# A three-block network on one Trainium2 core: the first two blocks of each product behind a norm taken together, unit by unit

**Profiler page.** The page is one execution under the profiler, slowest core; times in us unless marked ns, Lnnn a source line. Parts: engine busy times, 40 slices in busy tenths (PEclk is TensorE's granted clock), DMA queues, the critical chain, the costliest instruction groups (busy, mean ns, idle before and its releaser), DMA issues.

```text
span 2331.2 us, 38672 instructions
## 1 busy us (share of the span) xinstructions
PE 2185.6 (94%) x15049; PEld 2045.4 (88%) x15049; DVE 1756.1 (75%) x2381; ACT 932.8 (40%) x1480; POOL 53.3 (2%) x66
## 2 busy tenths in 40 slices
PE   2389999999999999999999999799999999999997
PEld 2389997889999878899999997699999999988886
DVE  6889998797899987878867857778885656554554
ACT  2155414325643053354454432255544444443443
POOL 0000000000000000032000000000000000000000
PEclk9599999999999999999999999899999999999999
DMA  9989955896998477969949984357876555565563
GB/s 330 351 277 347 303 154 185 277 322 201 316 349 255 127 260 254 310 176 298 365 125 321 361 294 152 97 180 264 273 260 174 184 182 180 182 216 188 188 192 126
DMA packets 390348, 559.29 MB, mean 240 GB/s; under 512 B 25543, under 2 KB 316943, under 8 KB 389724
## 3 DMA queue, kind: packets, MB, share of 16 engines
q1 hardware_dynamic: 386304, 550.70, 71.6%
q0 software_dynamic: 1456, 4.28, 0.8%
q10 hardware_dynamic: 2476, 2.82, 0.4%
HBM read 555.57 MB, written 2.18 MB: 239 GB/s over the span
## 4 chain that ended last, share of the span: by engine, by line
PE 79%; DVE 8%; DMA 6%; ACT 3%; issue 3%; SPq 0%; ACTq 0%; POOL 0%; DVEq 0%; POOLq 0%
PE gemm L1620 75%; DMA w_raw<-in_w_in 3%; DMA ada_first<-in_ada_w 2%; DVE w_lo L1105 2%; ACT w_hi L752 1%; PE stat L1642 1%; DVE ada_even L1073 1%; DMA w_raw<-in_w_out 1%; DVE ada_odd L1073 1%; PE bankO L1697 1%; DVE ada_acc L1092 0%; PE bankS L1805 0%; PE bankS L1804 0%; DVE scr L1145 0%; PE bankO L1894 0%
## 5 line engine op out<-in xcount | busy, mean ns | idle before, releaser
L1105 DVE TENSOR_TENSOR w_lo<-w_raw,w_hi 128x1024 fp32r<-128x1024 f32 x556 | 674.5, 1226 | 385.0 <-ACT w_hi L752 382.9
L1620 PE MATMUL gemm<-h_hi,w_hi 128*128 128x256 f32 (+2 forms) x3056 | 871.5, 285 | 23.7 <-DVE h_lo L1150 19.0
L1620 PE MATMUL gemm<-h_lo,w_hi 128*128 128x256 f32 (+2 forms) x3056 | 868.2, 284 | 0.0
L1620 PE MATMUL gemm<-h_hi,w_lo 128*128 128x256 f32 (+2 forms) x3056 | 868.1, 284 | 0.0
L752 ACT ACTIVATE w_hi<-w_raw 128x1024 fp32r<-128x1024 f32 x556 | 570.1, 1040 | 621.5 <-PE gemm L1620 474.0
L1620 PEld LDWEIGHTS gemm<-h_hi,w_hi 128*128 128x128 f32 (+2 forms) x3056 | 587.0, 192 | 25.8 <-issue 21.6
L1620 PEld LDWEIGHTS gemm<-h_lo,w_hi 128*128 128x128 f32 (+2 forms) x3056 | 587.1, 192 | 0.5
L1620 PEld LDWEIGHTS gemm<-h_hi,w_lo 128*128 128x128 f32 (+2 forms) x3056 | 586.7, 192 | 0.3
L1073 DVE SCALAR_TENSOR_TENSOR ada_even<-ada_raw,c_act,ada_even 128x1024 f32<-128x1024 f32 x160 | 204.9, 1280 | 5.6 <-DMA ada_raw<-in_w_ada 2.1
L1300 DVE SCALAR_TENSOR_TENSOR conv<-u_pad,dwT,conv 128x256 f32<-128x256 f32 x480 | 192.6, 488 | 0.1
L1073 DVE SCALAR_TENSOR_TENSOR ada_odd<-ada_raw,c_act,ada_odd 128x1024 f32<-128x1024 f32 x128 | 163.9, 1280 | 4.9 <-DMA ada_raw<-in_ada_w 2.2
(11 more groups left out here) (321 smaller groups left out, 2635.3 us busy)
## 6 DMA issues: line engine op xcount, KB each, us to landing
w_raw<-in_w_in SPq DMA_DIRECT2D x264, 512.0 KB, 5.4
w_raw<-in_w_up SPq DMA_DIRECT2D x176, 512.0 KB, 3.5
ada_raw<-in_ada_w SPq DMA_DIRECT2D x160, 512.0 KB, 7.4
ada_raw<-in_w_ada SPq DMA_DIRECT2D x160, 512.0 KB, 4.9
w_raw<-in_w_out SPq DMA_DIRECT2D x96, 512.0 KB, 6.6
w_raw<-in_w_down SPq DMA_DIRECT2D x88, 512.0 KB, 4.3
ada_first<-in_ada_w SPq DMA_DIRECT2D x32, 512.0 KB, 8.8
ada_late<-in_w_ada SPq DMA_DIRECT2D x32, 512.0 KB, 5.2
```

The costliest lines, as they stand in the source:

```text
L1105: dve.tensor_tensor(w_lo[:, fixed % PARTS, 0:sz], w_raw[:, fixed % RAW, 0:sz], w_hi[:, fixed % PARTS, 0:sz].bitcast(F32), ALU.subtract).th ...
L1620: last = pe.matmul(half(g, k, q), left, right, start=(kt == 0 and j == 0), stop=(u == len(g.units) - 1 and t == nk - 1 and j == len(parts) ...
```

**Timings so far.**

| what | value |
| --- | --- |
| time, median of 3 runs (lowest to highest) | 2334.72 us (2334.61 to 2335.0) |
| span of the profiled execution | 2331.2 us |
| mean granted TensorE clock of that execution | 0.978 |
| PE busy | 2185.6 us, 94% |
| DVE busy | 1756.1 us, 75% |
| ACT busy | 932.8 us, 40% |
| `w_lo` split of a whole unit on DVE, mean of one | 1226 ns |
| `w_hi` split of a whole unit on ACT, mean of one | 1040 ns |
| piece of modulation (`ada_even`, `ada_odd`) on DVE, mean of one | 1280 ns |
| mean DMA rate | 240 GB/s |

**Reference program.**

```python
for l in range(DEPTH):                      # first block, 2 layers
    h = rms_norm(x, norm_g[l]) * (1.0 + scale) + shift
    z = h @ w_in[l]                         # latents, k_rope, gates, conv inputs
    ...
    x = x + gate * y
h = modulate(rms_norm_2(x, g_norm1[l]), sh1, sc1)      # second block
qa, ka, va, oa, gates, qb, kb, vb = jnp.split(h @ w_in[l], IN_SPLITS, axis=-1)
...
h = modulate(rms_norm_2(x, g_norm2[l]), sh2, sc2)
x = x + ga2[:, None, :] * conv_glu(h, w_up[l], conv_w[l], conv_b[l], w_down[l])
```

**Patch.** The product behind each norm is cut in two products: its first two blocks are a "paired" product (`lat`, `qb`, `up0`), and the rest follows as before (`latb`, `qb2`, `upa`). In a paired product the units alternate: unit 0 of block 0, unit 0 of block 1, unit 1 of block 0, and so on, eight steps in all, and all of them go tile by tile. The first four steps are split before the norm. The splits of the last four, together with the modulation pieces that belong beside them, stand in the loops over the tiles of h, ahead of tiles 8, 10, 12 and 14. The read-out of both blocks stands with the splits of the product that follows. In the first network the copies into `h_full` move to the units beside the second half.

```diff
+LATER_UNITS = {8: 0, 10: 1, 12: 2, 14: 3}
...
+        self.paired = paired
...
+    def steps(self, k):
+
+
+        if not self.paired:
+            return [(k, k0, nk) for k0, nk in self.units]
+        half = len(self.units) // 2
+        return [(b, k0, nk) for k0, nk in self.units[k * half:(k + 1) * half] for b in range(2)]
+
+    def last_unit(self, i, k):
+
+        if self.paired:
+            return self.u0 + len(self.units) * 2 - 2 + k
+        return self.unit(i, k, len(self.units) - 1)[0]
...
-            G["lat", l] = product("lat", wi, 3, CB, full, 3, "a", h_hi, h_lo, plain(0), ada=(2 + 3 * l, 0, 1))
+            G["lat", l] = product("lat", wi, 2, CB, full, 2, "a", h_hi, h_lo, plain(0), ada=(2 + 3 * l, 0, 1), paired=True)
+            G["latb", l] = product("latb", wi, 1, CB, full, 1, "a", h_hi, h_lo, plain(2 * CB), ada=(2 + 3 * l, 8, 1))
             G["krope", l] = product("krope", wi, 1, ROPE, full, 1, "s", h_hi, h_lo, plain(O_ROPE), ada=(2 + 3 * l, 12, 1))
...
-        G["qb"] = product("qb", w2, 4, CB, full, 2, "a", h_hi, h_lo, plain(O_QB))
+        G["qb"] = product("qb", w2, 2, CB, full, 2, "a", h_hi, h_lo, plain(O_QB), paired=True)
+        G["qb2"] = product("qb2", w2, 2, CB, full, 2, "a", h_hi, h_lo, plain(O_QB + 2 * CB))
         G["kb"] = product("kb", w2, 4, CB, full, 2, "a", h_hi, h_lo, plain(O_QB + DC), ada=(8, 0, 1))
...
-        G["upa"] = product("upa", a["w_up_2"][0], 2 * UP_FIRST, CB, full, 2, "a", h_hi, h_lo,
-                           lambda i, k, B: i * CB + (1 - k) * DFF, ada=(11, 0, 0.5), early=True)
+        G["up0"] = product("up0", a["w_up_2"][0], 2, CB, full, 2, "a", h_hi, h_lo,
+                           lambda i, k, B: (1 - k) * DFF, ada=(11, 0, 0.5), early=True, paired=True)
+        G["upa"] = product("upa", a["w_up_2"][0], 2 * UP_FIRST - 2, CB, full, 2, "a", h_hi, h_lo,
+                           lambda i, k, B: CB + i * CB + (1 - k) * DFF, ada=(11, 4, 0.5), early=True)
...
             follower = after[id(g)]
+            if g.paired:
+                prep(follower, 0, 0, (g, 0, 1), beside, lambda: finish(0, 0))
+                finish(0, 1)
+                return
...
-                for u, (k0, nk) in enumerate(g.units):
+                for u, (b, k0, nk) in enumerate(g.steps(k)):
                     n, fixed = g.unit(i, k, u)
                     if fixed >= RAW:
                         sp.wait_ge(w_used, n - RAW + 1)
                     src = g.weights.rearrange("(k p) n -> p k n", p=P)[
-                        :, k0:k0 + nk, bass.ds(g.col(i, k, g.body), g.cols)]
+                        :, k0:k0 + nk, bass.ds(g.col(i, b, g.body), g.cols)]
                     dst = w_raw[:, fixed % RAW, 0:nk * g.cols].rearrange("p (k n) -> p k n", k=nk)
...
             for g in prods:
+                if g.paired:
+                    load(g, 0, 1, (g, 0, 0))
                 ahead(sp, g, load, none)
...
-            def prep(g, i, k, before=None, beside=None, done=None):
-
-                for u, (k0, nk) in enumerate(g.units):
+            def prep(g, i, k, before=None, beside=None, done=None, us=None):
+
+                for u, (_, k0, nk) in enumerate(g.steps(k)):
+                    if us is not None and u not in us:
+                        continue
                     n, fixed = g.unit(i, k, u)
                     if done is not None and u == min(len(g.units), PARTS) - 1 > 0:
                         done()
...
-            def norm(r, buf, shift):
+            def norm(r, buf, shift, g):
 
                 if r:
                     norm_root(r, buf)
                 if shift is not None:
                     for t in range(KT):
+                        if t in LATER_UNITS:
+                            prep(g, 0, 1, (g, 0, 0), us=(LATER_UNITS[t],))
                         act.wait_ge(t_ready, KT * r + t + 1)
                         act.activation(h_hi[:, t, :], buf[:, t, :], ACT.Identity,
                                        bias=mod[:, shift, t:t + 1]).then_inc(h_hi_ready, 1)
...
                 g = G["lat", l]
 
                 def full_copy(_, v, l=l):
-                    if v < KT // 2:
-                        for t in (2 * v, 2 * v + 1):
+                    if 4 <= v < 8:
+                        for t in range(4 * v - 16, 4 * v - 12):
                             ins = act.activation(h_full[:, t, :], scr[:, t, :], ACT.Identity, bias=mod[:, 3 * l, t:t + 1])
                         if v == KT // 2 - 1:
                             ins.then_inc(h_full_ready, 1)
 
                 halves(g, lambda i, k, q: lat[:, 2 * k + q, :], ACT.Copy, beside=full_copy)
-                wait_out(act, G["lat", l])
+                halves(G["latb", l], lambda i, k, q: lat[:, 4 + q, :], ACT.Copy)
+                wait_out(act, G["latb", l])
                 act.activation(lat_sq[:], lat[:], ACT.Square).then_inc(lat_squared, 1)
...
-            def prep(g, i, k, before=None, beside=None, done=None):
-
-
-                for u, (k0, nk) in enumerate(g.units):
+            def prep(g, i, k, before=None, beside=None, done=None, us=None):
+
+
+                for u, (_, k0, nk) in enumerate(g.steps(k)):
+                    if us is not None and u not in us:
...
+            def zero_for(g):
+
+                if g.ada[0] in ZEROED_POOL:
+                    dve.wait_ge(ada_zeroed, g.ada[0] + 1)
+                elif g.ada[0] not in ZEROED_EARLY:
+                    ada_zero(g.ada[0])
+
             def through(g, finish=none, beside=None):
 
-                if g.ada is not None and g.ada[1] == 0:
-                    if g.ada[0] in ZEROED_POOL:
-                        dve.wait_ge(ada_zeroed, g.ada[0] + 1)
-                    elif g.ada[0] not in ZEROED_EARLY:
-                        ada_zero(g.ada[0])
+                if g.ada is not None and g.ada[1] == 0 and not g.paired:
+                    zero_for(g)
                 ahead(dve, g, prep, finish, beside)
...
-            def norm(r, buf, gain, scale, shift):
+            def norm(r, buf, gain, scale, shift, g):
...
                 for t in range(KT + 2):
+                    if t == min(LATER_UNITS) and g.ada is not None:
+                        zero_for(g)
+                    if t in LATER_UNITS:
+                        prep(g, 0, 1, (g, 0, 0), us=(LATER_UNITS[t],))
                     if t < KT:
                         dve.scalar_tensor_tensor(out=buf[:, t, :], in0=xT[:, t, :], scalar=per_tile[:, t:t + 1],
...
-                    b = g.b0 + k
-                    if b >= 2:
-                        pe.wait_ge(g_free[b % 2], i * g.body + 2 * (b // 2))
-                    for u, (k0, nk) in enumerate(g.units):
+                    k_end = g.units[-1][0] + g.units[-1][1] - 1
+                    for u, (blk, k0, nk) in enumerate(g.steps(k)):
                         n, fixed = g.unit(i, k, u)
-                        tiles = by_tile and k == 0
+                        b = g.b0 + blk
+                        if k0 == 0 and b >= 2:
+                            pe.wait_ge(g_free[b % 2], i * g.body + 2 * (b // 2))
+                        tiles = by_tile and (k == 0 or g.paired)
                         if ready is not None and k == 0 and not by_tile:
                             pe.wait_ge(ready[0], ready[1](k0 + nk))
                         if g.native:
...
-                                last = pe.matmul(half(g, k, q), left, right, start=(kt == 0 and j == 0),
-                                                 stop=(u == len(g.units) - 1 and t == nk - 1 and j == len(parts) - 1))
+                                last = pe.matmul(half(g, blk, q), left, right, start=(kt == 0 and j == 0),
+                                                 stop=(kt == k_end and j == len(parts) - 1))
                         last.then_inc(w_used, 1)
```

More of the change, by code:

```diff
@@ L78, with __init__ @@
 class Product:
-    def __init__(self, name, weights, blocks, cols, units, body, kind, hi, lo, col, ada=None, early=False, last_early=False):
+    def __init__(self, name, weights, blocks, cols, units, body, kind, hi, lo, col, ada=None, early=False, last_early=False, paired=False):
         self.name, self.weights, self.blocks, self.cols = name, weights, blocks, cols
@@ L506, in wait_full @@
         def wait_full(e, g, i, k):
-            e.wait_ge(w_used, g.unit(i, k, len(g.units) - 1)[0] + 1)
+            e.wait_ge(w_used, g.last_unit(i, k) + 1)
         def wait_out(e, g):
@@ L573, in load @@
             def load(g, i, k, before=None, _=None, __=None):
-                if g is G["upa"] and before[0] is not g:
+                if g is G["up0"] and before[0] is not g:
                     sp.wait_ge(hA_ready, NHA)
-                for u, (k0, nk) in enumerate(g.units):
+                for u, (b, k0, nk) in enumerate(g.steps(k)):
                     n, fixed = g.unit(i, k, u)
@@ L585, in load @@
                     for m, j, row, f, _ in ada_pieces(before, u, len(g.units)):
-                        if before[0] is G["upa"]:
```

(31 more changed lines are left out.)

**Effect.**

| | before | changed |
| --- | --- | --- |
| median, us (lowest to highest) | 2334.86 (2334.61 to 2337.69) | 2358.59 (2356.44 to 2364.05) |
| span of the profiled execution, us | 2331.2 | 2356.7 |
| mean granted clock of it | 0.978 | 0.974 |

The account below looks back on a forecast made before the run. TensorE, not the tiles of h, was taken to bound the kernel behind the norms. Stops, late read-outs and the gain summed as 11 + 1 + 3.5 + 4 + 2 - 2.7, about 19 us slower: 2354 us, range 2342 to 2364.

Parts of the forecast that it names:

- TensorE and not the tiles bounded the kernel before: Behind the norms: TensorE needs 0.7 us a tile or more for one block, VectorE makes a tile in 0.8.
- the gain: TensorE's waits for `w_lo`: 2.7 us in all, the most that the pairing can win.
- The price of a stop: Tiles of `lat`: 5.1 us for two against TensorE's 2.8; two blocks end near 31 us, not 25: +5.5 us a layer.
- The product without pieces: `qb`, at the third norm: no modulation pieces, so only +1 us.
- The late read-out: Before the next block: a stall of about 4 us behind `up0`, about 1 us a layer behind `lat`.
- The layers' term: Read-out behind `lat`: the `h_full` copies delay ScalarE, about 1 us a layer.
- The clock: TensorE's new gaps may lower its clock again, as waits before the norms do: some us more, not in the sum.
- the unrounded sum: All priced terms together: 11 + 1 + 3.5 + 4 + 2 - 2.7, given as about 19 us.
- The rival: TensorE's half-clock backlog hides the later splits, read-outs are in time: 2329 us; faster by over 0.2%: chance 0.06.

**Why the prediction was right, and where its terms were off.**

- **The direction and the size.** 2354 us were forecast, within 2342 to 2364, and 2358.6 were measured. The main cause of the loss is that VectorE's chain of tiles stops, ahead of tiles 8, 10, 12 and 14, for weight splits (each behind ScalarE's high part) and modulation pieces. With both put behind the last tile and the pairing kept, the kernel took 2336.7 us: 21 of the 24 us came back, and the seven new waits of TensorE for `h_lo` (12.1 us) were gone.
- **TensorE and not the tiles bounded the kernel before, so there was little to win.** This was right. TensorE waited 19.0 us in all for the first tiles of the four norms, 2.7 us for `w_lo`, and never for a later tile. Of the 2.7 us that were taken off as the gain only 1.8 stood behind a norm. With tiles unstopped and read-outs in time the paired kernel took 2330.8 us against 2334.0, a ratio of 0.999 (0.998 to 1.0).
- **The price of a stop.** Two tiles of the latent products were reckoned at 5.1 us and took 5.14, against 2.8 us that TensorE needs for them in both blocks. The two blocks were to end 31 us behind their first matmul instead of 25, which gave 5.5 us a layer. Their 192 matmuls took 31.6 and 31.0 us, against 25.8 and 24.6 before: 5.8 and 6.4 us more. The mechanism was right, and the size nearly, but only 3.9 and 4.1 us of it are waits for tiles, the one thing that the term counted; most of the rest is the half clock behind them, about 1.5 and 1.7 us. That the two came out together near 5.5 is luck.
- **The product without pieces.** For the pair at the third norm +1 us was reckoned. TensorE waited 1.0 us for a tile there (5.2 us in two waits instead of 4.2 in one); the segment took 0.1 us more. At the fourth norm, with two pieces, 3.5 us were reckoned, and 3.0 us of waits for tiles came (7.0 instead of 4.0), with half clock behind them.
- **The late read-out.** It was expected at 4 us behind `up0` and 1 us in each layer. It was 3.7 us, and 2.6 and 2.3. The layers' term was mis-sized because only the copies into `h_full` were counted. ScalarE is held in the loop over the tiles until the last one, and has three splits and twelve copies ahead of the read-out, 7.6 us of work. It is thus in part a second effect of the stops: with the stops taken out alone the two waits fell from 4.9 to 1.9 us. With the read-out put one unit earlier alone the kernel took 2348.5 us, 9 to 10 us less than the changed kernel, where the term had been 6.
- **The clock is the term that the sum left out.** New gaps of TensorE were named as a cause of half clock, without a price. The waits of the trace changed by 12.1 + 4.9 + 3.7 - 2.7 = 18.0 us, beside the 18.8 of the unrounded sum. That these agree so well is luck in part: the waits for tiles were 3.4 us less than reckoned (12.1 against 15.5), and those for the read-outs 2.6 us more (8.6 against 6). The four segments grew by 8.1 + 8.9 + 0.1 + 9.2 = 26.3 us. The other 8 us are half clock, told only as "some us more". After a wait for tiles in the second layer PE was busy for 4 us at a mean granted clock of 0.57 and made 23 matmuls instead of 36, which is 1.5 us. Worked out from the time between matmuls (0.21 us at the lower clock, 0.12 at the full one), the five such stretches, three behind waits for tiles and two behind waits for a read-out, cost some 9 us, an estimate; PE's busy time grew by 9.8 us for the same matmuls. Behind the wait for `lat` the granted clock was 0.50 at first. 0.50 is the lower of its two levels, 1.2 GHz, and 1.00 the upper, 2.4 GHz. The Trainium skill, page "TensorE: Matmul & The Clock Gate", section "What's actually happening", calls the throttled state the default, which activity releases; these stretches agree, since the clock fell behind a gap and rose again while the engine was busy.
- **The rival.** That the backlog of the half-clock start would hide the splits was given 6 chances in 100 to make the kernel faster. At the third norm it did hide them nearly, at 3.9 us for two tiles. It did not hide stops of 5.1 us in either layer.

**What to carry to other kernels.**

Work that is put between the steps of a producer chain costs its whole length, and the handshake ahead of it, once the consumer has no backlog left: compare the new period of the chain with the consumer's rate, here 5.1 us against 2.8. When two blocks fill both pairs of banks at once, their read-out has only one unit's time (2.8 us), so it must stand ahead of everything that isn't needed sooner. And a piece of work that frees the slot of a load in a shared queue can't be put off for free: look at what the queue of loads waits for before moving it.

**What had not been expected of the hardware.**

- A queue of loads that waits 17.4 us for one small addition leaves the DMA engines idle (share 0.01 for 16 us) and hands the delay on, by way of the weight splits, to the read-out of PSUM: TensorE waited 8.6 us for it in that layer and 9.2 us in the other. Putting off pieces of 1.2 us won nothing: beside the next product they made the kernel slower, 2371.2 us against 2358.6, and together behind the last tile it took 2362.8, which is not apart from 2358.6 beyond the intervals.
- The length of a wait alone did not tell what the clock did. Behind a wait for `lat` of 2.3 us in one layer the granted clock was 0.50, while behind one of 2.6 us in the other it stayed at 1.00. In the second layer a wait of 3.4 us for a tile was followed by half clock in the changed kernel (a mean of 0.57 over 4 us), and by 1.00 in the one with the read-out one unit earlier. What made the difference is not shown, so some microseconds between such runs can be the clock's.
